# RWKV-7 encoder layer: Gram products, masks and a first substitution moved into the stage before the recurrence, and the recurrence rewritten

**Profile.** One profiled execution on the slowest core, in us unless ns is written; L12 is line 12 of the kernel. 1 busy time (PEld: TensorE's weight loads), 2 busy tenths in 40 slices (PEclk: granted clock), 3 DMA queues, 4 the chain that ended last, 5 costly groups with the idle time before them and its releaser, 6 DMA issues. The chain is left out here.

```text
span 1984.2 us, 30602 instructions; the slowest of 8 cores (1961.1 to 1984.2 us)
## 1 busy us (share of the span) xinstructions
PE 1727.6 (87%) x12913; PEld 1432.2 (72%) x12913; DVE 1025.5 (52%) x1577; ACT 649.4 (33%) x1053; POOL 394.6 (20%) x274
## 2 busy tenths in 40 slices
PE   2988999999999999996898966788888986797898
PEld 2776777888888887884676844567666785797897
DVE  7455253435343534347998605754444576634354
ACT  4224221212121222114565413344444552112243
POOL 2152323422341233200000234111111100300000
PEclk9898999999999999997999975777777786568899
DMA  6042102210221022014323324111111211204794
GB/s 191 22 140 64 43 21 64 64 43 22 64 64 42 23 64 64 28 58 103 109 48 101 94 77 124 40 30 34 34 34 35 45 21 34 40 15 128 238 306 139
DMA packets 207226, 144.49 MB, mean 73 GB/s; under 512 B 106367, under 2 KB 189439, under 8 KB 207090
## 3 DMA queue, kind: packets, MB, share of 16 engines
q1 hardware_dynamic: 201938, 125.36, 22.5%
q0 software_dynamic: 5152, 17.18, 3.0%
HBM read 123.05 MB, written 19.47 MB: 72 GB/s over the span
## 5 line engine op out<-in xcount | busy, mean ns | idle before, releaser
L109 PE MATMUL f_up<-l_x_hi,f_w_hi 128*128 128x512 f32 x704 | 281.5, 400 | 3.9 <-DVE f_t L902 3.9
L110 PE MATMUL f_up<-l_x_lo,f_w_hi 128*128 128x512 f32 x704 | 280.6, 399 | 0.0
L111 PE MATMUL f_up<-l_x_hi,f_w_lo 128*128 128x512 f32 x704 | 280.3, 398 | 0.0
L893 DVE TENSOR_TENSOR f_up<-f_up,everywhere 128x1024 f32<-128x1024 f32 x44 | 54.1, 1231 | 284.3 <-PE f_up L111 284.3
L109 PEld LDWEIGHTS f_up<-l_x_hi,f_w_hi 128*128 128x128 f32 x704 | 133.6, 190 | 36.8 <-issue 4.5
L111 PEld LDWEIGHTS f_up<-l_x_hi,f_w_lo 128*128 128x128 f32 x704 | 133.6, 190 | 32.5
L110 PEld LDWEIGHTS f_up<-l_x_lo,f_w_hi 128*128 128x128 f32 x704 | 133.7, 190 | 32.4 <-issue 0.2
L725 ACT ACTIVATE f_t<-f_up,l_taps 128x1024 f32<-128x1024 f32 x44 | 53.1, 1207 | 315.4 <-DVE f_up L893 315.4
L109 PE MATMUL f_dn<-f_a_hi,f_wo_hi 128*128 128x512 f32 x352 | 140.0, 398 | 15.2 <-DVE everywhere L916 8.3
L795 POOL TENSOR_TENSOR f_w_lo<-l_ff_w,f_w_hi 128x1024 fp32r<-128x1024 f32 x42 | 109.2, 2621 | 166.6 <-ACT f_w_hi L717 166.6
L110 PE MATMUL f_dn<-f_a_lo,f_wo_hi 128*128 128x512 f32 x352 | 138.8, 394 | 0.0
(11 more groups left out here) (552 smaller groups left out, 3659.3 us busy)
## 6 DMA issues: line engine op xcount, KB each, us to landing
l_ff_w<-ffn_in SPq DMA_DIRECT2D x44, 512.0 KB, 6.6
everywhere<-ffn_in SPq DMA_DIRECT2D x16, 1024.0 KB, 11.7
f_wo<-ffn_out SPq DMA_DIRECT2D x11, 1024.0 KB, 5.6
l_ff_wo<-ffn_out SPq DMA_DIRECT2D x11, 1024.0 KB, 13.8
l_ff_w<-ffn_in SPq DMA_DIRECT2D x6, 1024.0 KB, 12.0
l_mix_w<-w_rkv SPq DMA_DIRECT2D x10, 512.0 KB, 3.9
fn_x<-fnet_fold SPq DMA_DIRECT2D x8, 512.0 KB, 5.6
fn_xr<-x_feat SPq DMA_DIRECT2D x8, 512.0 KB, 4.8
```

Of the source, the lines that this page charges most:

```text
L109: pe.matmul(out, whi, xhi, start=first, stop=False)
L110: pe.matmul(out, whi, xlo, start=False, stop=False)
L111: return pe.matmul(out, wlo, xhi, start=False, stop=last)
L893: dve.tensor_tensor(flat, flat, rstd[:, :], ALU.mult).then_inc(s_scl, 1)
```

**Old kernel.**

| what | before |
|---|---|
| time, median of 3 runs (lowest to highest) | 2000.33 us (1982.87 to 2003.39) |
| the profiled execution: its time, and the span of its slowest core | 1985.92 us, 1984.2 us |
| TensorE busy over the span | 1727.6 us (87%) |
| DVE, ACT, POOL busy | 1025.5, 649.4, 394.6 us |
| last matmul of `states` begins | 1680.64 us |
| first matmul of `recurrence` begins | 1688.78 us |
| first merge (`merge`) begins | 1737.72 us |
| first DVE instruction of `own_output` begins | 1811.38 us |

**Computes.**

```python
def step(state, inp):
    r_t, w_t, k_t, v_t, a_t, b_t = inp
    sa = jnp.einsum('zbhij,zbhj->zbhi', state, a_t)
    state = (state * w_t[..., None, :] + sa[..., :, None] * b_t[..., None, :]
             + v_t[..., :, None] * k_t[..., None, :])
    y_t = jnp.einsum('zbhij,zbhj->zbhi', state, r_t)
    return state, y_t
# 1024 tokens, 16 heads of 64, 2 directions, everything fp32
```

**Modification.**

- In `states`, PE does the Gram products of both own chunks (`own_gram`): four groups of chunk 0 behind the thirteenth link of the last tile, the other twelve behind the fourteenth. Each product is now two matmuls of 64 columns of weights, written to the two halves of the PSUM partitions. DVE applies both masks in one 128-partition instruction per group (16 instead of 32), does the first substitution there, and builds the operands in 8 instructions of 128 partitions instead of 16 of 64.
- The queue of `states` writes chunk 0's blocks out and reads them back, stores and reads back the inverse, and then does the exchange of chunk 1's blocks; it waits for all of it before the stage ends.
- In `recurrence` the products with the value rows (`into_values`, `onward_values`, `output_values`) are matmuls of their own, of 64 rows, where they had been the other 64 rows of the same matmul as the state's. The state is read where DVE wrote it, so the copies by ScalarE into the paired tile, and POOL's copies of values, are gone; their results are added by DVE. The transposes (`turn`) become pairs of matmuls against the identity. Chunk 1's substitution is cut into pieces between chunk 0's steps.
- The buffers of the tiles are laid out anew, so that these live across the stages.

```diff
+                    if i == KT:
+                        for hh in range(2):
+                            sp.wait_ge(s["tri"], 4 + 4 * hh)
+                            for k in range(NB):
+                                p0 = HD * hh + 16 * k
+                                sp.dma_start(scr["blocks"][hh, k].rearrange("j s t -> s j t"),
+                                             T[0][p0:p0 + 16, :, hh, 0, 16 * k:16 * k + 16]).then_inc(s["own_wr"], 16)
+                        sp.wait_ge(s["own_wr"], 128)
+                        sp.dma_start(sub_o.rearrange("p s t -> p (s t)"),
+                                     scr["blocks"].rearrange("h k j s t -> (h k j) (s t)")).then_inc(s["own_rd"], 16)
+                        sp.wait_ge(s["own_inv"], 1)
+                        sp.dma_start(scr["inverse"].rearrange("h k j s t -> (h k j) (s t)"),
+                                     inv_o16.rearrange("p s t -> p (s t)")).then_inc(s["own_iw"], 16)
+                        sp.dma_start(scr["inverse_t"].rearrange("h k j s t -> (h k j) (s t)"),
+                                     invt_o.rearrange("p s t -> p (s t)")).then_inc(s["own_iw"], 16)
+                        sp.wait_ge(s["own_iw"], 32)
...
+                        for dst, name in ((DI_o, "inverse"), (DIt_o, "inverse_t")):
+                            for hh in range(2):
+                                for k in range(NB):
+                                    p0 = HD * hh + 16 * k
+                                    sp.dma_start(dst[p0:p0 + 16, :, 16 * k:16 * k + 16],
+                                                 scr[name][hh, k].rearrange("j s t -> s j t")).then_inc(s["own_ir"], 16)
+                        sp.wait_ge(s["own_rd"], 16)
+                        sp.wait_ge(s["tri"], 16)
+                        for hh in range(2):
+                            for k in range(NB):
+                                p0 = HD * hh + 16 * k
+                                sp.dma_start(scr["blocks"][hh, k].rearrange("j s t -> s j t"),
+                                             T[1][p0:p0 + 16, :, hh, 0, 16 * k:16 * k + 16]).then_inc(s["own_wr"], 16)
+                        sp.wait_ge(s["own_wr"], 256)
+                        sp.dma_start(sub_o.rearrange("p s t -> p (s t)"),
+                                     scr["blocks"].rearrange("h k j s t -> (h k j) (s t)")).then_inc(s["own_rd"], 16)
+                        sp.wait_ge(s["own_ir"], 256)
+                        sp.wait_ge(s["own_rd"], 32)
...
                     for f, src in ((2, ag_o[z]), (3, sg_o[z])):
-                        for hh in range(2):
-                            dve.tensor_tensor(operand(z, f, hh), order(src, z)[side[hh]], quad(so[z])[side[hh]],
-                                              ALU.mult).then_inc(s["bk"], 1)
...
+                def triangles(n):
+                    for g in range(8):
+                        hh, j0 = g // 4, 4 * (g % 4)
+                        dve.wait_ge(s["own_gram"], 8 * n + g + 1)
+                        dve.tensor_tensor(T[n][:, j0:j0 + 4, hh, :, :], pm[:, g % 2, :, :].rearrange("p (j f) t -> p j f t", f=2),
+                                          mask[:, :, :].unsqueeze(1).to_broadcast([P, 4, 2, CH]), ALU.mult).then_inc(s["tri"], 1)
+                def own_substitute():
+                    dve.wait_ge(s["own_rd"], 16)
+                    dve.wait_ge(s["mem2"], 2)
+                    for t in range(1, 16):
+                        after(dve, s["own_sub"], 2 * (t - 1))
+                        dve.tensor_tensor(prod_o[:, 0:t, 0:t], inv_o16[:, 0:t, 0:t].rearrange("p s j -> p j s"),
+                                          sub_o[:, 0:t, t:t + 1].rearrange("p s o -> p o s").to_broadcast([P, t, t]),
+                                          ALU.mult).then_inc(s["own_sub"], 1)
+                        dve.wait_ge(s["own_sub"], 2 * t - 1)
+                        dve.tensor_reduce(inv_o16[:, t, 0:t], prod_o[:, 0:t, 0:t], AX.X, ALU.add).then_inc(s["own_sub"], 1)
+                    dve.wait_ge(s["own_sub"], 30)
+                    dve.tensor_copy(invt_o, inv_o16.rearrange("p t j -> p j t")).then_inc(s["own_inv"], 1)
...
                     if i == KT - 1:
                         for z in range(NZ):
                             own_bk(z)
-                        for z in range(NZ):
                             own_g(z)
+                        for n in range(OWN // CH):
+                            triangles(n)
+                        own_substitute()
                         own_bonus()
...
+                def own_gram(n, some):
+                    pe.wait_ge(s["md"], MD_N * KT)
+                    pe.wait_ge(s["G"], 2 * NZ)
+                    pe.wait_ge(s["bk"], 2 * NZ)
+                    for g in some:
+                        hh, j0 = g // 4, 4 * (g % 4)
+                        after(pe, s["tri"], 8 * n + g - 1)
+                        for k in range(4):
+                            out = pm[:, g % 2, 2 * k:2 * k + 2, :].rearrange("p f t -> p (f t)")
+                            rhs = GA[half[hh], n, j0 + k, :, :]
+                            for f in range(2):
+                                mm = pe.matmul(out[half[f], :], BK[half[hh], n, j0 + k, (f + hh) % 2, :], rhs, start=True, stop=True)
+                        mm.then_inc(s["own_gram"], 1)
...
-                            link(i - 1, next(left))
+                            at = next(left)
+                            link(i - 1, at)
+                            if i == KT and at == NPOS - 2:
+                                own_gram(0, range(0, 4))
...
                     if i == KT:
+                        own_gram(0, range(4, 8))
+                        own_gram(1, range(8))
                         own_bonus()
...
+                def values(n, done, bank, left):
+                    pe.wait_ge(s[f"v{n}"], 64)
+                    for g, gs in parts:
                         for hh in range(2):
...
+                            for j in range(gs.start, gs.stop):
+                                mm = pe.matmul(bank[half[hh], g, j - gs.start, :], *left(j, hh), start=True, stop=True)
+                        mm.then_inc(s[done], 1)
+                def into_values(n, bank):
+                    values(n, "pe_xv", bank, lambda j, hh: (T[n][other[hh], j, hh, 0, :], V[n][other[hh], j, :]))
+                def onward_values(n, bank):
+                    pe.wait_ge(s["bt"], 4 * n + 4)
+                    values(n, "pe_sv", bank, lambda j, hh: (BT[n][other[hh], j, hh, :], V[n][other[hh], j, :]))
+                def output_values(n, bank):
+                    values(n, "pe_yv", bank, lambda j, hh: (V[n][other[hh], j, :], T[n][other[hh], j, hh, 1, :]))
+                def into(n):
+                    for g, gs in parts:
+                        if n:
+                            pe.wait_ge(s["st"], g + 1)
+                            pe.wait_ge(s["u"], g + 1)
+                        for hh in range(2):
+                            for j in range(gs.start, gs.stop):
+                                mm = pe.matmul(pq[half[hh], g, j - gs.start, :], GA[half[hh], n, j, 0, :], at_chunk[n][half[hh], j, :],
                                                start=True, stop=True)
                         mm.then_inc(s["pe_x"], 1)
...
-                                          stop=False)
-                                mm = pe.matmul(py[half[hh], g, k, :], UV[q][:, j, hh, :], LR[q][:, j, 1 + hh, :],
-                                               start=False, stop=True)
+                            for j in range(gs.start, gs.stop):
+                                o = py[half[hh], g, j - gs.start, :]
+                                pe.matmul(o, at_chunk[n][half[hh], j, :], GA[half[hh], n, j, 1, :], start=True, stop=False)
+                                mm = pe.matmul(o, U[n][half[hh], j, :], T[n][half[hh], j, hh, 1, :], start=False, stop=True)
...
+                merge(0, pm)
+                into_values(0, py)
+                into(0)
+                turn(0)
+                solve(0, "pe_u1", pm, M[0], X[0], "x")
+                turn(1)
+                solve(0, "pe_u2", pq, M[0], U1, "u1")
+                pe.wait_ge(s["xv"], 2)
+                onward_values(0, py)
+                solve(0, "pe_u3", pm, M[0], U2, "u2")
+                pe.wait_ge(s["sv"], 2)
+                into_values(1, py)
+                solve(0, "pe_u", pq, DIt[0], U3, "u3")
+                pe.wait_ge(s["xv"], 4)
+                output_values(0, py)
+                onward(0)
+                pe.wait_ge(s["yv"], 2)
+                for hh in half:
                     for j in range(NP):
-                        mm = pe.matmul(pg[h, 0, 0, j:j + 1], first[h, j, :], ask[h, j // KT, j % KT:j % KT + 1], start=True,
+                        mm = pe.matmul(py[hh, 0, 0, j:j + 1], first[hh, j, :], ask[hh, j // KT, j % KT:j % KT + 1], start=True,
                                        stop=True)
```

(157 more changed lines are left out.)

357 lines of the change are left out of this document (116 added, 241 removed).

**Predicted.** The prediction took the kernel here for a chain with PE as the limit at its ends. Little gain before the merge and about 98 us after it summed to about 22 us longer: 2020 us, range 1994 to 2044.

**After the run.** Slower: a run takes 3.6% more time than it did.

| what | before | after |
|---|---|---|
| time, median of 4 runs (lowest to highest) | 1994.28 us (1982.87 to 2003.39) | 2061.28 us (2059.59 to 2070.14) |
| the profiled execution: its time, span of its slowest core | 1985.92 us, 1984.2 us (core 1) | 2070.14 us, 2068.4 us (core 3) |
| TensorE busy | 1727.6 us | 1808.1 us |
| thirteenth link to first merge, core 1 of both | 1673.27 to 1737.72: 64.5 us | 1679.36 to 1737.86: 58.5 us |
| first merge to first DVE instruction of `own_output`, slowest core | 1737.72 to 1811.38: 73.7 us | 1741.12 to 1892.65: 151.5 us |

The ratio of the times is 1.0365, with a 95% interval of 1.0296 to 1.0433: the change made the kernel 67 us slower. In some executions the cores of a die show a lower granted clock and the kernel takes some per cent longer; every ratio here compares executions without that, while a median is over all.

A forecast was written before the change was run, and what follows sets the result against it.

The forecast's parts named there:

- The stage before: In `states`: Gram groups, first substitution and exchanges gain little; the merge starts at about 1738, where it started before.
- The added work: From the merge on: 24 units of 32 matmuls instead of 18, and 4 of turning moved behind the merge.
- the price of 3.2: In the recurrence: a unit of 64 records costs 3.2 us at full clock, from 404 records in 20 us.
- about 22: Whole kernel: about 22 us longer, with the recurrence ending near 1836, where it ended at 1810.
- The clock: In the recurrence: units priced at full clock, plus about 9 us for a first stretch at half clock.
- a first stretch at half clock, as PE idles before it: At the recurrence's start: about 9 us added for half clock after idle time.
- the term of 98 us: Recurrence from the merge: 77 us of units, 8 to 12 turning, 3 ask, about 9 at half clock.
- The strongest way to the other side: From the Gram products on: full clock kept, array halves overlap, 2 us a unit; stages end 10 us earlier, 1990 us.
- The copies that went away: In the recurrence: the removed copies lay mostly beside PE; no size of their own given.

**Why the direction was right and the size wrong.**

The forecast was 2020 us, in a range of 1994 to 2044, with a chance of 0.50 for slower by over 1%; 2061 us was measured. The main cause of the measured 67 us is that TensorE ran the whole recurrence at half clock (1.2 instead of 2.4 GHz), because the change turned its 128-row matmuls into 64-row ones, and with them went what had raised the clock. The stretch from the first merge to the next stage took 151.5 us at a granted clock of 0.50, where it had taken 73.7 us at 0.80. With 128-row tiles in the changed kernel, and the same number of matmuls, it took 98.0 us at 0.91, and the kernel 2004.98 us. The reverse, 64-row tiles in the kernel before with nothing else changed, held it at 0.50 and made it 1.35% slower (2013.01 us).

The 77.8 us by which the stretch grew can be followed step by step. The kernel before with 64-row tiles took 101.0 us, 27.3 more, from the clock alone. With the products of the value rows besides as matmuls of their own, 6 sets of 32 more, it took 133.1, another 32.1. The remaining 18.4 are the transposes (12.2 us in the changed kernel) and the products with one column each (6.0), which both lie behind the merge only after the change.

- **The stage before: nearly right, 6 us too pessimistic.** The prediction said that the Gram products (products of the chunk's operands, moved into this stage), the wait of the substitution for all sixteen mask groups and the exchanges through DRAM would leave the first merge of the recurrence where it was. From the thirteenth link, one of the last steps of that stage's chain, to the first merge core 1 took 58.5 us, where it had taken 64.5. The order was as predicted: the substitution began 20 us behind the last link, at 1713.52. So the move gained about 6 us, a small part of the result.
- **The added work: right in count, and in size at full clock.** The prediction counted 6 more units (a unit is a set of 32 matmuls), and 4 of transposes behind the merge, and gave the stretch about 98 us. With 128-row tiles in the changed kernel the stretch took 98.0 us, of which some 17 were at half clock (a mean of 0.91), and the kernel was 1.0% slower than before (0.62 to 1.39%), which is 20 us. That is no measure of the work alone, as the clock was 0.91 against 0.80; on a core on which the kernel before was at 1.00 from 1732 on, its stretch took 64.8 us. Where the changed kernel had 32 matmuls of 128 rows put ahead of its first merge, its 64-row tiles ran at full clock for a while, and a unit took 3.0 us: the price of 3.2 holds at that clock. One sum does not come out: from 1810 to 1836 are 26 us and not "about 22", and 26 would have made the forecast some 2026 us, still within its range and 35 us under the measured time.
- **The clock: the step that failed.** The prediction gave a unit 3.2 us, the price at full clock, and added 9 us for "a first stretch at half clock, as PE idles before it". So it took the idle time ahead for what holds the clock down, and a full clock for what follows by itself once TensorE is busy. The 24 units cost 5.4 us each or more, the first stretch lasted to the end, and the term of 98 us measured 151.5. The allowance for half clock was 9 us and should have been some 62 (151.5 less the 89 us of the other terms). The trace of the kernel before already held the sign: on its slowest core 64-row products were at 0.50 with PE busy for all of every window from 1755 to 1770, and the rise came only behind the start of 128-row products at 1769.01. The error was to take 1.00 from one window, which came behind 128-row products and held some, and to carry that price over to a stream in which nothing raises the clock.
- **The strongest way to the other side did not come about.** It supposed that the denser stream would keep full clock, and that a unit would cost 2 us because the halves of the array overlap. Density was there, 150.4 us busy out of 151, and the clock was not.
- **The copies that went away were off the path, as said.** ScalarE, which had made them, was busy 16.55 us in the 151 us of the recurrence, and 16.71 us in the 73 us before; TensorE was busy for 150.41 us of the one and 71.24 us of the other.

The Trainium skill, in "TensorE: Matmul & The Clock Gate", Part 1, says that "the default state is throttled, and activity releases the throttle", with two levels, half and full. This case agrees on the two levels: sustained stretches stand at 0.50 or at 1.00. It differs where activity is read as being busy: 151 us in which TensorE was busy for 150.4 stayed at 0.50, and the measurement decides.

The experiments tell the height of the tiles from the count and the density, and show that the start has a share but not the whole: with 32 matmuls of 128 rows ahead of the first merge the changed kernel took 2031.36 us, in a single execution. There the 64-row tiles held 1.00 for some 40 us, until products of one column each came; then the clock fell to 0.50 and no 64-row stream raised it again. In the kernel before, too, it stayed at 1.00 through the 64-row products on the three cores where TensorE waited 0.62 to 0.65 us ahead of them, and fell to 0.50 on the five where it waited 0.94 to 1.29. So what the rows bear out is that 64-row tiles do not raise the clock, not that they lower it. What exactly lowers it was not isolated.

The experiments do not tell the number of rows from the share of the array: a tile of 128 rows by 64 columns covers half of it, one of 64 by 64 a quarter. One observation speaks for the rows, without settling it. The Gram products of the kernel before, tiles of 64 rows by 128 columns and so also half of the array, ran from 1690 to 1710 with TensorE busy for all of the 20 us, at 0.50:

```profile
1690.00:1710.00 20.00, 20.00 (x112) 19.54 (x112) 13.13 (x20) 3.20 (x5) 14.56 (x20) 0.50 0.30 62
```

**What to carry to other kernels.**

Before a matmul over 128 rows is split into two over 64, look at what the clock of the stretch rests on: here the change with 128-row tiles kept cost 20 us, and the lost clock some 53 us more (the two ratios, 1.0365 and 1.0100, differ by 2.65% of 1994 us). Price a matmul stream by a window whose tile shapes are those of the new stream, and ask what in the new stream would raise the clock, and what would raise it again after a fall. If a stretch of 64-row tiles can't be avoided, keep products of full height ahead of them and among them; in the kernel before, 8 of 18 units of 32 matmuls were of 128 rows, and the mean clock was 0.80. Whether moving the single-column products out of the stretch would keep the clock up was not tried.

**What the runs showed of the hardware.**

- A stream of fp32 matmuls on 64 by 64 tiles, TensorE busy for 128.9 to 129.0 of 129 us, stayed at a granted clock of 0.50 on all eight cores.
- Behind 32 matmuls of 128 rows, which took 5.6 us, the clock was 1.00, and 64-row tiles alone then held it for some 40 us. It fell to 0.50 behind products of one column each, on all eight cores, and the 64-row tiles behind these did not bring it back.
- At full clock a set of 32 matmuls of 64 rows took 3.0 us.
- At half clock a set of 32 matmuls of 64 rows took 5.4 us, and one of 128 rows about as long (5.62 us for 64 records, with the clock rising near the end): the smaller tile saved nothing where the matmuls of one half of the array came in a row. The transposes, whose matmuls alternate between the halves of the output, were faster. Timeline of PE of the changed kernel:

```profile
1752.19 5.29 PE L2998 MATMUL wkv_pq<-l_first,everywhere 64*64 64x64 f32 x58
...
1757.55 6.04 PE L2966 MATMUL wkv_pz<-l_idn,l_even 64*64 64x64 f32 x116
```

116 records in 6.04 us, where 58 took 5.29 us. The Trainium skill, in "TensorEngine Tiling (Array Packing)", Overview, has tiles of 64 by 64 work independently of each other, for up to twice the speed when a dimension is 64 or less; the trace agrees for the alternating order, with 1.75 times the rate (116 in 6.04 us against 58 in 5.29 us), and shows that the order of issue decides whether it is had.
